# Four weight sums of a feed-forward turn: formed by VectorE instead of GpSimd, in a two-block transformer kernel on one core

## The chip, the core and the metric

The kernel runs on one core of a Trainium2 chip. The metric is device time in microseconds of one execution. The kernel before has a median of 3489.7 us over three runs (3488.18 to 3491.91). All times inside the kernel come from one profiled execution and are counted from the start of its span.

## The reference, cut to what matters

Two blocks run one after the other on 512 tokens of width 1024, in float32. The first block has two layers, each with two feed-forward parts around a mixer and a cross attention; the second has two layers with one feed-forward part each. That makes six feed-forward parts, and the change lies in them alone:

```python
def swiglu(h, w_gate, w_up, w_down):
    return (jax.nn.silu(h @ w_gate) * (h @ w_up)) @ w_down
...
x = x + 0.5 * swiglu(rms_norm(x, ffn1_norm[l]), ffn1_w_gate[l], ffn1_w_up[l], ffn1_w_down[l])
...
h = h + (jax.nn.silu(u @ w_gate[l]) * (u @ w_up[l])) @ w_down[l]
```

The hidden width is 2816, that is 22 tiles of 128 columns.

## The kernel before, in words

Activations lie transposed: 128 channels in the partitions, 512 tokens along the free axis, 8 such blocks. A weight tile is 128 output columns by all 1024 inputs, 128x1024 in SBUF. It is loaded into one of four slots of `raw` (RING = 4). ScalarE rounds it to `w_hi` (`round_weights`, L1080) and VectorE forms the remainder `w_lo` (`rest_of_weights`, L1537). Every product is then three matmuls, hi by hi, hi by lo and lo by hi. A plain tile (`chunk`) is 24 matmuls of 512 columns, L542 to L544. The instruction streams of the engines are written out by hand and joined by semaphores alone: what stands first in an engine's stream is done first, and a wait holds everything behind it on that engine.

A feed-forward part goes through its 22 hidden tiles in three groups of 8, 8 and 6 (`F_GROUPS`). In a group a **turn** handles two hidden tiles, so four weight tiles: tiles n and n+1 (gate and up) as plain chunks, tiles n+2 and n+3 (gate and up) as a fast pair. `fast_pair` splits the two tiles and the activations into halves and forms the four half-size blocks by seven products of 256 columns in place of eight, L583 to L585, 84 matmuls. Four of the products want sums of weight halves: s3 = a11 + a21, s1 = a21 + a22, s2 = s1 + a11, s4 = s2 + a12. The first turn of group 0 is done plainly, tile by tile, and in the very first feed-forward part the whole of group 0. So there are 57 turns with a fast pair. Behind each group come 8 tiles of the down projection.

How the sums are handed on in a turn:

- GpSimd (`fast_sums`, L2257) waits until the sums of the turn before have been split (`s_split`), and until both raw tiles have landed; then it makes the four sums, L2277 to L2280, into `w_sum` and counts `s_made`.
- ScalarE (`fast_pairs`, L1123) waits for `s_made` and rounds all four at once, 128x2048, to `sum_hi`; then come its other steps of the turn.
- VectorE (`rest_of_sums`, L1601) forms `sum_lo` behind the first gate (L1643) of the turn and counts `s_split`.
- TensorE does two products of the fast pair without the sums, then waits for `s_split` before the third.
- SyncE loads the tiles; before tile n+2 it waits for `s_made`, so that no raw half is overwritten before it has been summed (`load_ffn`).

At the start of a feed-forward part VectorE also forms four sums of activations (`summed`, L1609 to L1617) and their remainders (`rest_of_summed`, L1623), and spreads the norm's scale (`split_diag`); the latter is the same in both kernels.

The sums' place in VectorE's turn, before:

```python
m = i + (FAST_PAIRS * fast + FAST_AT[g])
gate(At(n, i), i * 2 + f0)
rest_of_sums(m)
rest_of_weights(At(n, i))
up(At(n + 1, i), i * 2 + f0, i * 2)
rest_of_weights(At(n + 2, i))
fast_gate(At(n + 2, i), m, i * 2 + (f0 + 1))
fast_up(At(n + 3, i), m, i * 2 + (f0 + 1), i * 2 + 1)
```

Of the kernel before, what the change touches and what calls it, by code (L numbers as in the profile page):

```python
# [29 lines left out]
ALU = mybir.AluOpType  # L30
# [10 lines left out]
CH = KT * P  # L41
HC = CH // 2
# [44 lines left out]
F_GROUPS = [(0, 8), (8, 8), (16, 6)]  # L87
F_TILES = F // P
FAST = {0: 0, 3: 1, 4: 2, 7: 3, 9: 4, 11: 5}
FAST_PAIRS = 10  # L90
FAST_AT = [-4, 0, 4, 7]


def quick(q, g):

    return FAST[q] if q in FAST and (q or g) else None

S1, S3, S2, S4 = range(4)
# [15 lines left out]
O_FFN2 = O_WO + 8  # L114
N_L1 = O_FFN2 + N_FFN
O2_OUT = 24
O2_FFN = O2_OUT + 8
# [91 lines left out]
def two_blocks(nc, A, out):  # L209
    ctx = ExitStack()  # L210
    with ctx:
# [7 lines left out]
        raw = sb("raw", [P, RING, CH])  # L219
# [71 lines left out]
        w_sum = view(10752, 4 * HC)  # L291
# [1238 lines left out]
        def _(v):  # L1530
# [62 lines left out]
            def finish(q, k, gain):  # L1593

                v.wait_ge(u_rounded, k + 8 * q + 1)
                rest(tile(u_hi, k), tile(u_lo, k), tile(x, k), col(gain), u_ready)

            def rest_of_sums(m):

                v.wait_ge(s_rounded, m + 1)  # L1600
                tt(sum_lo[:, :], w_sum, f32(sum_hi[:, :]), ALU.subtract).then_inc(s_split, 1)  # L1601
# [32 lines left out]
            def ffn(n, q, f, gain, factor, more=True):  # L1634

                for g, (f0, fn) in enumerate(F_GROUPS):
                    fast = quick(q, g)

                    def gate(p, f_at):
                        if f_at is not None:  # L1640
                            v.wait_ge(f_ready, F_TILES * f + (f_at - 1) + 1)
                        v.wait_ge(tiles, p.no + 1)
                        tt(gate_t, bank[p.slot][:, :], rstd[:, :], ALU.mult).then_inc(taken, 1)  # L1643
# [36 lines left out]
                    if g == 0:  # L1680
# [14 lines left out]
                        if not q:  # L1695
                            tables()
                        up(At(n + 3), 1, 1)
                    with chain.loop(v, 1 if g == 0 else 0, fn // 2, 2 if fast is None else 6) as i:
                        if fast is None:
                            for jj in range(2):  # L1700
                                rest_of_weights(At(n + 2 * jj, i))
                                gate(At(n + 2 * jj, i), i * 2 + (f0 + jj))
                                up(At(n + 2 * jj + 1, i), i * 2 + (f0 + jj), i * 2 + jj)
                        else:
                            m = i + (FAST_PAIRS * fast + FAST_AT[g])
                            gate(At(n, i), i * 2 + f0)
                            rest_of_sums(m)
                            rest_of_weights(At(n, i))
# [4 lines that stand above are left out]
# [31 lines left out]
                    n = n + 8  # L1744
# [477 lines left out]
        def _(pool):  # L2222
# [31 lines left out]
                    chain.done(pool, tt(j_inv, j_var, minus_half[:, 0:NQ], ALU.pow))  # L2254
                tt(inv, var, minus_half[:, 0:NQ], ALU.pow).then_inc(stat_inv, 1)

            def fast_sums(n, q):  # L2257

                fast = FAST[q]
                pool.wait_ge(stat_diag, q + 1)  # L2260

                def part(j):
                    return w_sum[:, j * HC:(j + 1) * HC]

                for g, (f0, fn) in enumerate(F_GROUPS):
                    if quick(q, g) is None:
                        n = n + 2 * fn + 8
                        continue
                    with chain.loop(pool, 1 if g == 0 else 0, fn // 2, 2) as i:
                        p, m = At(n + 2, i), i + (FAST_PAIRS * fast + FAST_AT[g])  # L2270
                        p1 = p.plus(1)
                        a11, a12 = raw[:, p.slot, 0:HC], raw[:, p.slot, HC:CH]
                        a21, a22 = raw[:, p1.slot, 0:HC], raw[:, p1.slot, HC:CH]
                        pool.wait_ge(s_split, m + 1)
                        pool.wait_ge(raw_in[p.slot], (p.turn + 1) * 16)
                        pool.wait_ge(raw_in[p1.slot], (p1.turn + 1) * 16)
                        tt(part(S3), a11, a21, ALU.add)  # L2277
                        chain.done(pool, tt(part(S1), a21, a22, ALU.add))
                        chain.done(pool, tt(part(S2), part(S1), a11, ALU.add))
                        tt(part(S4), part(S2), a12, ALU.add).then_inc(s_made, 1)  # L2280
                    n = n + 2 * fn + 8

            nc.gpsimd.memset(par_in[:, 2 * P:3 * P], 0.0).then_inc(pool_set, 1)
            nc.gpsimd.memset(minus_half, -0.5).then_inc(pool_set, 1)
            nc.gpsimd.memset(half_pi, math.pi / 2).then_inc(pool_set, 1)
# [4 lines left out]
            for l in range(2):  # L2290
                L = L1_AT[l]
                turned = from_slot(L + O_OUT)
                fast_sums(L, 4 * l)
                squares(L + N_FFN - 8, 4 * l + 1)


                r0, n0 = ROPES * l, L + O_MIX
                norm_inv(4 * l + 1)
                for i in range(2):
                    ins = nc.gpsimd.memset(a_pad[i][:, 0:PAD], 0.0)  # L2300
                ins.then_inc(pads, 1)

                for c in range(4, N_IN1):
                    for n in taps_at(c):
                        if n < 2:
                            continue
                        pool.wait_ge(tap_made, MADE * l + n + 1)
                        if n >= 4:
                            pool.wait_ge(tap_added, ADDED * l + n - 3)
                        tt(conv[n % 2], conv[n % 2], tap_t[n % 4], ALU.add).then_inc(tap_added, 1)  # L2310
                pool.wait_ge(taken, n0 + C_Q + RING)
                pool.wait_ge(tap_added, ADDED * (l + 1))
                for c in range(2):
                    g = G_SC + 2 * SC_TAPS * l + c
                    chain.done(pool, ts(yb_t[c], c_pad[c][:, 0:S], col(g), None, ALU.mult))
                    for j in (1, 2):
                        chain.done(pool, ts(sc_t, c_pad[c][:, j:j + S], col(g + 2 * j), None, ALU.mult))
                        chain.done(pool, tt(yb_t[c], yb_t[c], sc_t, ALU.add))
                    tt(yb_t[c], yb_t[c], b_gate[c], ALU.mult).then_inc(y_made, 1)
                    pool.wait_ge(y_made, 2 * l + c + 1)  # L2320
                for c in range(2):
                    pool.wait_ge(ln_cent, 2 * l + c + 1)
                    tt(y_buf[c], conv[c], conv[c], ALU.mult).then_inc(ln_sq, 1)
                pool.wait_ge(ln_v, l + 1)
                tt(ln_inv, ln_var, minus_half[:, 0:NQ], ALU.pow).then_inc(ln_i, 1)

                squares(L + O_OUT, 4 * l + 2)
                norm_inv(4 * l + 2)
                pool.wait_ge(mem_sq, 2 * l + 2)
                chain.done(pool, ts(mem_var, mem_var, 1.0 / D, EPS, ALU.mult, ALU.add))  # L2330
                tt(mem_inv, mem_var, minus_half[:, 0:2], ALU.pow).then_inc(mem_i, 1)
                squares(L + O_WO, 4 * l + 3)
                norm_inv(4 * l + 3)
                fast_sums(L + O_FFN2, 4 * l + 3)
                squares(L + O_FFN2 + N_FFN - 8, 4 * l + 4)
                norm_inv(4 * l + 4)

            for l in range(2):
                L = L2_AT[l]
                turned = from_slot(L + O2_OUT)  # L2340
                if l:
                    norm_inv(8 + 2 * l)
                def power(var_, c, ready, count, e):
                    pool.wait_ge(ready, count)
                    tt(var_[:, c], var_[:, c], minus_half[:, c], ALU.pow).then_inc(e, 1)

                for h in range(2):
                    power(d_var, slice(4 * h, 4 * h + 4), d_var_set, 4 * l + h + 1, d_inv_set)
                power(r_var, slice(0, 8), r_var_set, 2 * l + 1, r_inv_set)
                for h in (2, 3):  # L2350
                    power(d_var, slice(4 * h, 4 * h + 4), d_var_set, 4 * l + h + 1, d_inv_set)
                power(r_var, slice(8, 16), r_var_set, 2 * l + 2, r_inv_set)
                squares(L + O2_OUT, 9 + 2 * l)
                norm_inv(9 + 2 * l)
                fast_sums(L + O2_FFN, 9 + 2 * l)
                if l:
                    n = L + O2_FFN + N_FFN - 8
                    pool.wait_ge(taken, n + RING + 1)
                    clear_sum()
                    for k in range(KT - 1):  # L2360
                        pool.wait_ge(taken, n + k + RING + 1)
                        if k:
                            pool.wait_ge(sq_sum, 8 * 11 + k)
                        add_square(k)
                else:
                    squares(L + O2_FFN + N_FFN - 8, 10)
# [25 lines left out]
```

## Time and profile before

| what | value |
|---|---|
| median of three runs | 3489.7 us (3488.18 to 3491.91) |
| the profiled execution | 3487.0 us, span 3485.2 us |
| TensorE busy, matmuls | 3432.3 us (98%) in 18454 |
| VectorE busy | 2421.6 us (69%) in 3375 |
| ScalarE busy | 1407.1 us (40%) in 2163 |
| GpSimd busy | 959.5 us (28%) in 631 |
| DMA, mean | 93 GB/s |

Busy time is the union of an engine's instructions as the profiler shows them. Matmuls are pipelined and their ends are modelled, so starts are the surer thing to read on TensorE. A line number is that of the kernel before.

### The profile page before, as it was taken

The numbers are of one execution on the slowest core, as the hardware profiler recorded it, in microseconds if no ns is written. First come the engines' busy times: TensorE is split into PE (matmuls) and PEld (weight loads), VectorE is DVE, ScalarE is ACT, GpSimd is POOL, SyncE is SP. The second block draws the span as 40 slices with busy tenths as digits, with TensorE's granted clock in tenths as the row PEclk, the third lists the DMA queues.
The fourth block names the chain that finished last, engine by engine and source line by source line (L and its number), as shares of the span: only waits on it lengthen the run. The fifth ranks groups of instructions, "written<-read, shape, count | busy, mean of one in ns | idle before, by whom it ended". The sixth has DMA issues, their size and how long they took to land.

```text
span 3485.2 us, 51264 instructions
## 1 busy us (share of the span) xinstructions
PE 3432.3 (98%) x18454; PEld 2863.7 (82%) x18454; DVE 2421.6 (69%) x3375; ACT 1407.1 (40%) x2163; POOL 959.5 (28%) x631
## 2 busy tenths in 40 slices
PE   8999999999999999999999999999999999999998
PEld 7888786878888888878687888887888888888887
DVE  6677897468567967779756856765696585567755
ACT  4333365344334433336534433434443343443333
POOL 0112394123112411239412311230322130041213
PEclk9999999999999999999999999999999999999999
DMA  5332432423333333243242333331233333223331
GB/s 159 97 99 88 104 103 67 115 79 91 103 97 90 97 103 98 87 106 103 67 115 80 91 102 97 91 91 55 85 96 97 97 95 86 61 73 108 97 97 61
DMA packets 621280, 324.65 MB, mean 93 GB/s; under 512 B 13488, under 2 KB 616520, under 8 KB 621128
## 3 DMA queue, kind: packets, MB, share of 16 engines
q1 hardware_dynamic: 617096, 317.15, 31.4%
q10 hardware_dynamic: 4032, 5.51, 0.7%
q8 instruction: 91, 1.49, 0.2%
q14 instruction: 61, 0.50, 0.0%
HBM read 314.75 MB, written 2.10 MB: 91 GB/s over the span
## 4 chain that ended last, share of the span: by engine, by line
PE 85%; DVE 6%; issue 5%; ACT 2%; POOL 2%; DMA 0%; ACTq 0%; SPq 0%; DVEq 0%; POOLq 0%
PE bank L544 20%; PE bank L542 20%; PE bank L543 20%; PE bank L583 5%; PE bank L585 5%; PE bank L584 5%; PE bank L696 1%; POOL mem L2310 1%; PE bank L698 1%; PE bank L697 1%; DVE w_lo L1537 1%; PE bank L682 1%; PE bank L900 1%; PE bank L884 1%; PE bank L936 1%
## 5 line engine op out<-in xcount | busy, mean ns | idle before, releaser
L1080 ACT ACTIVATE w_hi<-raw 128x1024 fp32r<-128x1024 f32 x602 | 635.3, 1058 | 1193.3 <-PE bank L544 1181.0
L1537 DVE TENSOR_TENSOR w_lo<-raw,w_hi 128x1024 fp32r<-128x1024 f32 x602 | 838.8, 1395 | 203.0 <-ACT w_hi L1080 202.7
L544 PE MATMUL bank<-u_hi,w_lo 128*128 128x512 f32 x1920 | 763.6, 398 | 0.0
L542 PE MATMUL bank<-u_hi,w_hi 128*128 128x512 f32 x1920 | 761.1, 396 | 1.9 <-DVE mem L1546 1.5
L543 PE MATMUL bank<-u_lo,w_hi 128*128 128x512 f32 x1920 | 756.5, 394 | 0.0
L542 PE MATMUL bank<-h_hi,w_hi 128*128 128x512 f32 (+1 forms) x1568 | 605.9, 386 | 5.6 <-DVE h_lo L1541 4.9
L544 PE MATMUL bank<-h_hi,w_lo 128*128 128x512 f32 (+1 forms) x1568 | 608.9, 388 | 0.0
L543 PE MATMUL bank<-h_lo,w_hi 128*128 128x512 f32 (+1 forms) x1568 | 603.3, 385 | 0.0
L2277 POOL TENSOR_TENSOR mem<-raw 128x512 f32<-128x512 f32 x57 | 105.8, 1855 | 1335.0 <-DMA raw<-in_ffn_w_up 540.3
L542 PEld LDWEIGHTS bank<-u_hi,w_hi 128*128 128x128 f32 x1920 | 360.5, 188 | 91.9 <-issue 6.7
L543 PEld LDWEIGHTS bank<-u_lo,w_hi 128*128 128x128 f32 x1920 | 360.6, 188 | 87.0
L544 PEld LDWEIGHTS bank<-u_hi,w_lo 128*128 128x128 f32 x1920 | 360.4, 188 | 85.2
L1627 DVE SCALAR_TENSOR_TENSOR x<-bank,x 128x512 f32 (+1 forms) x192 | 132.4, 689 | 374.0 <-PE bank L544 373.9
L542 PEld LDWEIGHTS bank<-h_hi,w_hi 128*128 128x128 f32 x1568 | 294.3, 188 | 72.7 <-DVE h_lo L1541 7.5
L543 PEld LDWEIGHTS bank<-h_lo,w_hi 128*128 128x128 f32 x1568 | 294.6, 188 | 67.4 <-issue 0.5
L544 PEld LDWEIGHTS bank<-h_hi,w_lo 128*128 128x128 f32 x1568 | 294.5, 188 | 63.7
L2310 POOL TENSOR_TENSOR mem<-mem,spare 128x512 f32<-128x512 f32 x120 | 169.4, 1446 | 106.9 <-ACT spare L1302 106.5
L583 PE MATMUL bank<-t_hi,sum_hi 128*128 128x256 f32 x684 | 190.4, 278 | 3.4 <-DVE sum_lo L1601 3.4
L584 PE MATMUL bank<-t_lo,sum_hi 128*128 128x256 f32 x684 | 189.4, 277 | 0.0
L585 PE MATMUL bank<-t_hi,sum_lo 128*128 128x256 f32 x684 | 189.3, 277 | 0.0
L2229 POOL TENSOR_TENSOR mem<-mem 128x512 f32<-128x512 f32 x95 | 174.1, 1833 | 7.4
L2228 POOL TENSOR_TENSOR mem<-x 128x512 f32 (+1 forms) x95 | 136.4, 1435 | 87.5 <-DVE x L1627 74.9
(300 smaller groups left out, 5722.1 us busy)
## 6 DMA issues: line engine op xcount, KB each, us to landing
raw<-in_w_in SPq DMA_DIRECT2D x96, 512.0 KB, 3.8
raw<-in_ffn_w_gate SPq DMA_DIRECT2D x88, 512.0 KB, 3.9
raw<-in_ffn_w_up SPq DMA_DIRECT2D x88, 512.0 KB, 3.8
raw<-in_ffn_w_down SPq DMA_DIRECT2D x64, 512.0 KB, 3.9
raw<-in_w_gate SPq DMA_DIRECT2D x44, 512.0 KB, 3.9
raw<-in_w_up SPq DMA_DIRECT2D x44, 512.0 KB, 3.8
raw<-in_w_out SPq DMA_DIRECT2D x32, 512.0 KB, 4.1
raw<-in_xa_wkv SPq DMA_DIRECT2D x32, 512.0 KB, 4.0
```

Source lines behind the costliest of these rows:

```text
L542: mm(o, w_hi[:, s, w], rhs_hi[:, r], start=k == order[0], stop=False)
L543: mm(o, w_hi[:, s, w], rhs_lo[:, r], start=False, stop=False)
L544: ins = mm(o, w_lo[:, s, w], rhs_hi[:, r], start=False, stop=k == order[-1])
L583: mm(o, wh, rh, start=k == 0, stop=False)
L584: mm(o, wh, rl, start=False, stop=False)
L585: ins = mm(o, wl, rh, start=False, stop=k == KT // 2 - 1)
L1080: a(w_hi[:, p.slot, :], raw[:, p.slot, :], ACT.Copy).then_inc(rounded, 1)
L1537: tt(w_lo[:, p.slot, :], raw[:, p.slot, :], f32(w_hi[:, p.slot, :]), ALU.subtract).then_inc(split, 1)
L1627: stt(tile(x, k), bank[p.slot][:, :], factor, tile(x, k), ALU.mult, ALU.add).then_inc(taken, 1)
L2228: chain.done(pool, tt(square, tile(x, k), tile(x, k), ALU.mult))
L2229: tt(sumsq, sumsq, square, ALU.add).then_inc(sq_sum, 1)
L2310: tt(conv[n % 2], conv[n % 2], tap_t[n % 4], ALU.add).then_inc(tap_added, 1)
```

## The change

VectorE makes the four weight sums, as the first thing in each turn, by a new function `weight_sums`; GpSimd's function `fast_sums` and its three calls go. The new function waits for the two raw tiles. It does not wait for `s_split`, as that is counted by VectorE itself earlier in its own stream. `s_made` is still what ScalarE and SyncE wait for. Nothing else is altered.

```diff
+            def weight_sums(p, m):
+
+                p1 = p.plus(1)
+                s1, s3, s2, s4 = (w_sum[:, j * HC:(j + 1) * HC] for j in range(4))
+                a11, a12 = raw[:, p.slot, 0:HC], raw[:, p.slot, HC:CH]
+                a21, a22 = raw[:, p1.slot, 0:HC], raw[:, p1.slot, HC:CH]
+                v.wait_ge(raw_in[p.slot], (p.turn + 1) * 16)
+                v.wait_ge(raw_in[p1.slot], (p1.turn + 1) * 16)
+                tt(s3, a11, a21, ALU.add)
+                chain.done(v, tt(s1, a21, a22, ALU.add))
+                chain.done(v, tt(s2, s1, a11, ALU.add))
+                tt(s4, s2, a12, ALU.add).then_inc(s_made, 1)
...
                             m = i + (FAST_PAIRS * fast + FAST_AT[g])
+                            weight_sums(At(n + 2, i), m)
                             gate(At(n, i), i * 2 + f0)
                             rest_of_sums(m)
...
-            def fast_sums(n, q):
...
-                        pool.wait_ge(s_split, m + 1)
-                        pool.wait_ge(raw_in[p.slot], (p.turn + 1) * 16)
-                        pool.wait_ge(raw_in[p1.slot], (p1.turn + 1) * 16)
-                        tt(part(S3), a11, a21, ALU.add)
-                        chain.done(pool, tt(part(S1), a21, a22, ALU.add))
-                        chain.done(pool, tt(part(S2), part(S1), a11, ALU.add))
-                        tt(part(S4), part(S2), a12, ALU.add).then_inc(s_made, 1)
...
-                fast_sums(L, 4 * l)
...
-                fast_sums(L + O_FFN2, 4 * l + 3)
...
-                fast_sums(L + O2_FFN, 9 + 2 * l)
```

VectorE's stream where a feed-forward part enters its first turn with a fast pair, before. `mem` holds the products, the sums and most temporaries; the row with `bank,rstd` is the gate of tile n.

```order
L1537 TENSOR_TENSOR w_lo<-raw,w_hi 128x1024 [waits rounded]
L1541 SCALAR_TENSOR_TENSOR h_lo<-mem,h_hi 128x512 [waits f_rounded]
L202 UNCONDITIONAL_BRANCH
L202 ISA
L1642 ISA [waits f_ready]
L1643 TENSOR_TENSOR mem<-bank,rstd 128x512 [waits tiles]
L1600 REGISTER_ALU
L1601 TENSOR_TENSOR sum_lo<-mem,sum_hi 128x2048 [waits s_rounded]
```

The same place in the changed kernel, its lines renumbered (L1606 to L1609 are the sums, L1656 the gate, L1614 the remainder of the sums):

```order
L1537 TENSOR_TENSOR w_lo<-raw,w_hi 128x1024 [waits rounded]
L1541 SCALAR_TENSOR_TENSOR h_lo<-mem,h_hi 128x512 [waits f_rounded]
L202 UNCONDITIONAL_BRANCH
L202 ISA
L1605 ISA [waits raw_in3]
L1606 TENSOR_TENSOR mem<-raw 128x512 [waits raw_in0]
L1607 TENSOR_TENSOR mem<-raw 128x512
L196 ISA
L1608 TENSOR_TENSOR mem<-mem,raw 128x512 [waits chain_v]
L196 REGISTER_ALU
L1609 TENSOR_TENSOR mem<-mem,raw 128x512 [waits chain_v]
L1654 ISA
```

Four adds stand ahead of the gate; two of them wait for the add before them.

GpSimd's stream between the norm's power and the loop of the sums, before, in layer 1's second feed-forward part (small 128x4 is that power):

```order
L2255 TENSOR_TENSOR small<-small 128x4 [waits stat_var]
L202 UNCONDITIONAL_BRANCH [waits stat_diag]
L202 ISA
L2275 ISA [waits s_split]
L2277 TENSOR_TENSOR mem<-raw 128x512 [waits raw_in1,raw_in0]
L2278 TENSOR_TENSOR mem<-raw 128x512
L196 ISA
L2279 TENSOR_TENSOR mem<-mem,raw 128x512 [waits chain_p]
L196 REGISTER_ALU
L2280 TENSOR_TENSOR mem<-mem,raw 128x512 [waits chain_p]
```

The same place in the changed kernel:

```order
L2269 TENSOR_TENSOR small<-small 128x4 [waits stat_var]
L2246 MEMSET mem 128x512 [waits taken]
L2253 MEMSET mem 128x512 [waits chain_p]
L202 UNCONDITIONAL_BRANCH [waits chain_p]
L202 ISA
```

The power is now followed at once by the clearing of the sums of squares, which waits for the last group's down projection.

## Rows read from the trace of the kernel before

**Rows 1.** The page's first part: busy time, share of the span, instructions.

```profile
PE 3432.3 (98%) x18454; PEld 2863.7 (82%) x18454; DVE 2421.6 (69%) x3375; ACT 1407.1 (40%) x2163; POOL 959.5 (28%) x631
```

**Rows 2.** Timeline of TensorE, first matmuls of a turn and after it: start, duration (us).

```profile
213.28 0.40 PE L542 MATMUL bank<-u_hi,w_hi 128*128 128x512 f32 x1
...
234.29 0.40 PE L542 MATMUL bank<-h_hi,w_hi 128*128 128x512 f32 x1
```

**Rows 3.** Line L1601: who waited for it (us, times); then one such wait, timeline.

```profile
L1601 DVE TENSOR_TENSOR sum_lo<-mem,sum_hi x57: 2280/2283/2294, 156.7 to 3418.1; 128x2048 fp32r<-128x2048 f32 x57
...
  PE bank L583: 3.4, 5
...
829.93 0.39 PE L583 MATMUL bank<-t_hi,sum_hi 128*128 128x256 f32 x1 [0.84 <-DVE sum_lo L1601]
```

**Rows 4.** Timeline of VectorE at the start of a feed-forward part.

```profile
802.45 1.22 DVE L1609 TENSOR_TENSOR sums<-sums 128x1024 f32<-128x1024 f32 x1
803.71 2.20 DVE L1612 TENSOR_TENSOR sums<-sums 128x1024 f32<-128x1024 f32 x1
805.83 2.31 DVE L1614 TENSOR_TENSOR sums<-sums 128x1024 f32<-128x1024 f32 x1
808.18 2.19 DVE L1617 TENSOR_TENSOR sums<-sums 128x1024 f32<-128x1024 f32 x1
810.29 0.68 DVE L1643 TENSOR_TENSOR mem<-bank,rstd 128x512 f32<-128x512 f32 x1
...
826.12 0.68 DVE L1541 SCALAR_TENSOR_TENSOR h_lo<-mem,h_hi 128x512 fp32r<-128x512 f32 x1
826.95 0.69 DVE L1643 TENSOR_TENSOR mem<-bank,rstd 128x512 f32<-128x512 f32 x1
827.59 2.29 DVE L1601 TENSOR_TENSOR sum_lo<-mem,sum_hi 128x2048 fp32r<-128x2048 f32 x1
```

**Rows 5.** Timeline of ScalarE, the rounding of the sums at that place.

```profile
825.64 1.91 ACT L1123 ACTIVATE sum_hi<-mem 128x2048 fp32r<-128x2048 f32 x1
```

**Rows 6.** GpSimd at that place (timeline); its first sum over the whole run (groups).

```profile
802.96 1.87 POOL L2277 TENSOR_TENSOR mem<-raw 128x512 f32<-128x512 f32 x1 [2.51 <-DVE diag_lo L1571]
...
809.37 2.16 POOL L2280 TENSOR_TENSOR mem<-mem,raw 128x512 f32<-128x512 f32 x1
...
L2277 POOL TENSOR_TENSOR mem<-raw 128x512 f32<-128x512 f32 x57 | 105.8, 1855 | 1335.0 <-DMA raw<-in_ffn_w_up 540.3 <-DVE sum_lo L1601 521.0 <-DMA raw<-in_w_up 261.4
```

**Rows 7.** Timeline of VectorE, L1612 in the first feed-forward part, GpSimd idle.

```profile
131.47 1.22 DVE L1612 TENSOR_TENSOR sums<-sums 128x1024 f32<-128x1024 f32 x1
```

**Rows 8.** Timeline of VectorE in two turns: GpSimd adding (205), GpSimd idle (217, 225).

```profile
205.08 1.67 DVE L1651 TENSOR_TENSOR mem<-mem 128x512 f32<-128x512 f32 x1
...
217.07 0.69 DVE L1541 SCALAR_TENSOR_TENSOR h_lo<-mem,h_hi 128x512 f32 x1
...
225.29 0.68 DVE L1650 SCALAR_TENSOR_TENSOR mem<-mem 128x512 f32<-128x512 f32 x1
226.01 0.69 DVE L1651 TENSOR_TENSOR mem<-mem 128x512 f32<-128x512 f32 x1
226.62 1.22 DVE L1537 TENSOR_TENSOR w_lo<-raw,w_hi 128x1024 fp32r<-128x1024 f32 x1
```

**Rows 9.** Stretches, one turn: us, busy time of each engine, PEclk, DMA share, GB/s.

```profile
213.28:234.29 21.01, 21.01 (x134) 18.82 (x133) 16.28 (x22) 9.28 (x11) 0.00 (x0) 1.00 0.40 117
```

**Rows 10.** ScalarE rounds tile n+2 (timeline); three loads issued together, us to landing.

```profile
207.41 1.05 ACT L1080 ACTIVATE w_hi<-raw 128x1024 fp32r<-128x1024 f32 x1
...
raw<-in_w_in SPq DMA_DIRECT2D x3, 512.0 KB, 5.2
```

**Rows 11.** TensorE's clock: a long wait, the stretch behind it, a shorter wait elsewhere.

```profile
533.74 1.23 PE L791 MATMUL bank<-mem 64*128 64x256 f32 x4 [3.74 <-DVE small L1968]
...
531.80:538.70 6.90, 4.28 (x15) 2.18 (x15) 3.79 (x17) 6.43 (x18) 6.45 (x6) 0.51 0.00 0
...
2305.00:2312.00 7.00, 5.50 (x38) 4.77 (x37) 5.60 (x17) 3.70 (x6) 0.48 (x1) 1.00 0.00 0
```

More of the change, by code:

```diff
@@ L1697, in ffn @@
                         up(At(n + 3), 1, 1)
-                    with chain.loop(v, 1 if g == 0 else 0, fn // 2, 2 if fast is None else 6) as i:
+                    with chain.loop(v, 1 if g == 0 else 0, fn // 2, 2 if fast is None else 8) as i:
                         if fast is None:
@@ L2255, in norm_inv @@
                 tt(inv, var, minus_half[:, 0:NQ], ALU.pow).then_inc(stat_inv, 1)
-            def fast_sums(n, q):
[L2259 to L2273, printed above, removed]
-                        pool.wait_ge(s_split, m + 1)
-                        pool.wait_ge(raw_in[p.slot], (p.turn + 1) * 16)
-                        pool.wait_ge(raw_in[p1.slot], (p1.turn + 1) * 16)
-                        tt(part(S3), a11, a21, ALU.add)
-                        chain.done(pool, tt(part(S1), a21, a22, ALU.add))
-                        chain.done(pool, tt(part(S2), part(S1), a11, ALU.add))
-                        tt(part(S4), part(S2), a12, ALU.add).then_inc(s_made, 1)
-                    n = n + 2 * fn + 8
             nc.gpsimd.memset(par_in[:, 2 * P:3 * P], 0.0).then_inc(pool_set, 1)
```

## The prediction, made before the changed kernel was run

> **What bounds the kernel now.** I read the page first: TensorE is busy for 98% of the span, VectorE for 69%, GpSimd for 28% [rows 1]. Busy matmuls are modelled, so I looked next at starts. A turn with GpSimd at rest, from its first matmul to the first of what follows, takes 21.01 us [rows 2]; in that stretch TensorE is busy for all 21.01 us at full clock, VectorE for 16.28 and ScalarE for 9.28 [rows 9]. It has 48 matmuls of 512 columns and 84 of 256. So inside a turn only TensorE's own stream counts, and whoever else works there is beside it. Then I asked where TensorE waits for the sums at all. Of 57 roundings of the sums, `sum_lo` kept it waiting 5 times, 3.4 us together; one of these is the 0.84 us wait at 829.93 [rows 3]. The five are the first turns with a fast pair in five of the six feed-forward parts, where VectorE comes late out of the norm. In the other 52 turns nobody on TensorE waits for a sum. What the change can give or take on the path therefore lies in these five places, unless it makes a new wait in every turn.
>
> **GpSimd's part, removed.** 57 times four adds; the first of the four lines alone is 105.8 us [rows 6]. Worth nothing by itself: GpSimd is off the path, and mostly waits for VectorE or for a load there.
>
> **VectorE's part, added.** Four adds of 128x512 with both inputs in SBUF. The nearest row is L1651, the same shape: 0.69 us when GpSimd is at rest. A dependent successor starts 0.72 us behind its forerunner (225.29 to 226.01), an independent one 0.61 us (226.01 to 226.62) [rows 8]. The second add depends on nothing, the third and fourth on the add before: 0.61 + 0.72 + 0.72 + 0.69 = **2.74 us** a turn.
>
> **What VectorE gets back.** While GpSimd adds, VectorE's operations with two SBUF inputs stretch: L1651 takes 1.67 us in place of 0.69 [rows 8], L1612 2.20 in place of 1.22 [rows 4, 7]. At the start of a feed-forward part the four activation sums run from 802.45 to 810.29, 7.84 us [rows 4], with GpSimd's four adds beside them from 802.96 on [rows 6]. Undisturbed they are 4 x 1.22 = 4.88 us. So VectorE reaches the gate at 810.29 some **2.96 us** sooner. I take it that this lead is kept down to the turn: the tiles that it reads behind that are finished by TensorE well before, and ScalarE's roundings between (tanh, four of activations) start on VectorE's word and move with it.
>
> **The five places, worked out.** The first turn's gate began at 826.95 [rows 4]. VectorE now stands there at 826.95 - 2.96 = 823.99, makes the four sums, and is done at 823.99 + 2.74 = 826.73. ScalarE began to round the sums at 825.64 [rows 5], as GpSimd had made them by 809.37 + 2.16 = 811.53 [rows 6]; now it can't before 826.73, that is 1.09 us later. VectorE's `sum_lo` starts when that rounding ends (827.55 then, 827.59 for `sum_lo` [rows 4, 5]), so it moves by the same 1.09 us, and TensorE waits for it already. Each of the five waits grows by about 1.1 us: **5 x 1.1 = 5.5 us**. I take the undisturbed prices because no engine reads beside VectorE there any more. Bounds: adds at 0.61 us each throughout give 2.44 us, so 0.8 us a place and 4.0 us in all; 0.2 us more of semaphore and register work for the new waits gives 1.3 and 6.5 us. If the activation sums stayed as slow as they are (some other cause than GpSimd), each place would be late by 1.09 + 2.96 = 4.05 us, 20 us in all. Downward, the most there is to win is all five waits, 3.4 us.
>
> **The other 52 turns, costed at nothing.** Cover: VectorE has 21.01 - 16.28 = 4.73 us idle in an undisturbed turn [rows 9]; 2.74 us and some register work leave nearly 2 us. The order within the turn also holds. `h_lo` of the turn before ends at 217.07 + 0.69, 4.5 us into the turn [rows 8]; the four sums then end near 7.4, ScalarE's rounding of 1.91 near 9.3, `sum_lo` of 2.29 near 11.6. TensorE wants it after the plain chunks and two of the seven products, which is two thirds of the turn's columns, so at about 14. That is 2.4 us of cover. At the first turn of a later group VectorE is freer still. By these rows the 52 turns stand in the sum with 0. The Trainium skill, "Perfetto Trace Analysis", section "Optimizing Scalar/DVE Operations", says that with a saturated VectorE it may make sense to hand some of its work to ScalarE or even GpSimd, so it speaks against this change where VectorE is full; by that rule the sum would be that of rival (b), and the undisturbed turn does not bear it out.
>
> **The loads.** The sums free the raw halves, so tiles n+2 and n+3 of the next turn are now asked for only about 7.4 us into a turn, both at once; before, their sums were done in the turn ahead. ScalarE rounds tile n+2 at 207.41 [rows 10], 15.1 us into a turn that began 21.01 us before 213.28; three loads issued close together landed 5.2 us after issue [rows 10]. So they are there by 13 at the latest, 2 us early. The queue's next load waits for `w_lo` anyway. Nothing.
>
> **The sum.** The profiled execution took 3487.0 us (span 3485.2); with +5.5 it would be 3492.5. It stands 2.7 us below the median of the three runs, 3489.7. On that median the forecast is 3489.7 + 5.5 = **3495.2 us**, slower by 0.16%. A measurement of this kernel can tell about 0.2% from no change, 7.0 us; so I forecast no change that can be told.
>
> **Rivals.** (a) **The five waits don't grow.** If the lead of 2.96 us came out larger, or the sums cheaper, ScalarE would find them made when it comes, and the time stays at 3489.7; if the waits went too, 3486.3. For it: the lead exceeds the price of the sums, 2.96 against 2.74. Against it: ScalarE gains the lead too, and must then wait for sums that used to be made long before. Chance 0.15.
>
> (b) **VectorE becomes the bound of each turn**, which is slower. It does so from the point where a turn costs it more than 21.01 us, 1.96 us over my 19.05. Then every microsecond over costs 57, so half a microsecond over gives 3518. Against it: the adds of GpSimd, which stretched its work, go at the same time. Chance 0.06.
>
> (c) **The clock falls behind the longer wait**, which is slower. After a wait of 3.74 us the granted clock was 0.51 for 6.9 us, the lower of the two levels, 1.2 GHz; a stretch of 7 us with 1.5 us of idle TensorE kept 2.4 GHz [rows 11]. A wait of 0.84 us becomes one of 1.9 us, between the two. If each brought such a fall, half of 6.9 us is lost each time, 17 us in all: 3512. Against it: TensorE is dense on both sides of the wait, and before the fall it had short and scattered work. "TensorE: Matmul & The Clock Gate", Part 1, in the Trainium skill says that the throttled state is the default and that idleness brings it back. By that rule longer waits would cost more than their length; no row here shows it at 1.9 us. Chance 0.07.
>
> (d) **The activation sums stay slow**, or the loads come late: 20 us, 3510. Chance 0.05.
>
> **How the numbers follow.** The forecast has 0.67, with 3493.7 to 3496.2 by the bounds and some 2 us more either way by the spread of the runs. The cases (b), (c) and (d), 0.18 together, lie above 3500 and are left out; case (a) begins at 3486.3 and is taken in from 3488.5. Range 3488.5 to 3500. Slower by over 0.2%, above 3496.7: (b), (c), (d) and a small part of the forecast, 0.22. Faster by over 0.2%, below 3482.7, would want more than all five waits: 0.02. The rest, 0.76, is the same.
>
> **What would show it.** Right: TensorE still starts its turns 21.01 us apart; it waits for `sum_lo` 5 times, 8 to 9 us together, the wait near 830 being 1.9 us; the activation sums take 1.22 us each; GpSimd's busy time falls by some 400 us; VectorE's total hardly moves, as adds come and stretching goes; ScalarE's rounding of the sums is seen to wait for VectorE. Wrong: turns over 21.01 us, or a PEclk below 1 after a first turn, or no longer wait at the five places.

## The result, and the profile after

| | before | after |
|---|---|---|
| median (15 runs each) | 3489.7 us (3487.65 to 3492.13) | 3496.98 us (3493.68 to 3499.23) |
| the profiled execution | 3487.0 us, span 3485.2 | 3493.88 us, span 3492.1 |

The ratio is 1.0019 [1.0013, 1.0026]: 7.3 us more by the medians, 0.21%. The interval lies wholly above 1, so the loss is small but real. The profiled execution of the changed kernel lies 3.1 us below its median, that of before 2.7 us below its own, so the two profiles compare well: 6.9 us more in the changed one.

The page of the changed kernel, first part and three of its groups, in the columns of [rows 1] and [rows 6]:

```profile
PE 3434.0 (98%) x18454; PEld 2866.2 (82%) x18454; DVE 2449.9 (70%) x3603; ACT 1409.0 (40%) x2163; POOL 568.2 (16%) x403
...
L583 PE MATMUL bank<-t_hi,sum_hi 128*128 128x256 f32 x684 | 191.1, 279 | 7.9 <-DVE sum_lo L1614 7.9
L1123 ACT ACTIVATE sum_hi<-mem 128x2048 fp32r<-128x2048 f32 x57 | 109.5, 1921 | 217.7 <-DVE mem L1609 217.7
...
L1614 DVE TENSOR_TENSOR sum_lo<-mem,sum_hi 128x2048 fp32r<-128x2048 f32 x57 | 130.7, 2292 | 76.0 <-ACT sum_hi L1123 76.0
```

GpSimd is 391 us less busy than in [rows 1]; VectorE, which took over 57 times 2.74 = 156 us of adds, only 28 us more. TensorE's wait for `sum_lo` went from 3.4 us [rows 3] to 7.9. New are two waits that come in each of the 57 turns: ScalarE waits for VectorE's last sum, and VectorE for ScalarE's rounding, 1.33 us on average.

VectorE at the start of the part that [rows 4] show (timeline; in the new numbering L1622 to L1630 are the activation sums, L1606 to L1609 the weight sums, L1614 is `sum_lo`, L1656 the gate):

```profile
802.64 1.22 DVE L1622 TENSOR_TENSOR sums<-sums 128x1024 f32<-128x1024 f32 x1
803.89 1.22 DVE L1625 TENSOR_TENSOR sums<-sums 128x1024 f32<-128x1024 f32 x1
805.03 1.22 DVE L1627 TENSOR_TENSOR sums<-sums 128x1024 f32<-128x1024 f32 x1
806.29 1.23 DVE L1630 TENSOR_TENSOR sums<-sums 128x1024 f32<-128x1024 f32 x1
807.43 0.68 DVE L1656 TENSOR_TENSOR mem<-bank,rstd 128x512 f32<-128x512 f32 x1
...
813.12 0.70 DVE L1541 SCALAR_TENSOR_TENSOR h_lo<-mem,h_hi 128x512 fp32r<-128x512 f32 x1 [1.76 <-ACT h_hi L1151]
...
823.27 0.69 DVE L1541 SCALAR_TENSOR_TENSOR h_lo<-mem,h_hi 128x512 fp32r<-128x512 f32 x1
823.87 0.69 DVE L1606 TENSOR_TENSOR mem<-raw 128x512 f32<-128x512 f32 x1
824.47 0.68 DVE L1607 TENSOR_TENSOR mem<-raw 128x512 f32<-128x512 f32 x1
825.19 0.69 DVE L1608 TENSOR_TENSOR mem<-mem,raw 128x512 f32<-128x512 f32 x1
825.92 0.69 DVE L1609 TENSOR_TENSOR mem<-mem,raw 128x512 f32<-128x512 f32 x1
826.53 0.68 DVE L1656 TENSOR_TENSOR mem<-bank,rstd 128x512 f32<-128x512 f32 x1
828.70 2.29 DVE L1614 TENSOR_TENSOR sum_lo<-mem,sum_hi 128x2048 fp32r<-128x2048 f32 x1 [1.49 <-ACT sum_hi L1123]
```

ScalarE and TensorE at the same place:

```profile
826.75 1.92 ACT L1123 ACTIVATE sum_hi<-mem 128x2048 fp32r<-128x2048 f32 x1 [3.86 <-DVE mem L1609]
...
831.05 0.38 PE L583 MATMUL bank<-t_hi,sum_hi 128*128 128x256 f32 x1 [1.76 <-DVE sum_lo L1614]
```

The activation sums take 1.22 us each, and VectorE is through to `h_lo` at 823.27 in place of 826.12. The four weight sums run from 823.87 to 826.61, 2.74 us. Then the chain is as before: rounding, `sum_lo`, TensorE. Its wait grew from 0.84 [rows 3] to 1.76 us.

The other turns are as long as before; the one of [rows 2] takes 21.02 us (timeline of TensorE, then VectorE's `sum_lo` in that turn):

```profile
213.83 0.40 PE L542 MATMUL bank<-u_hi,w_hi 128*128 128x512 f32 x1
...
234.85 0.40 PE L542 MATMUL bank<-h_hi,w_hi 128*128 128x512 f32 x1
```

```profile
222.97 2.29 DVE L1614 TENSOR_TENSOR sum_lo<-mem,sum_hi 128x2048 fp32r<-128x2048 f32 x1 [1.47 <-ACT sum_hi L1123]
```

`sum_lo` ends 11.4 us into this turn, in time for TensorE; the prediction had 11.6.

One thing more happens behind the second of the five waits, which ends at 1191.48 (stretches, columns as in [rows 9]):

```profile
1188.50:1192.00 3.50, 1.77 (x15) 1.56 (x14) 2.86 (x2) 3.01 (x4) 0.00 (x0) 1.00 1.06 282
1192.00:1195.40 3.40, 3.40 (x18) 3.40 (x18) 3.37 (x5) 0.78 (x2) 0.00 (x0) 0.50 0.45 131
1195.40:1200.00 4.60, 4.60 (x41) 4.60 (x41) 4.49 (x9) 1.67 (x3) 0.00 (x0) 1.00 0.45 134
```

For 3.4 us the granted clock is 0.50, the level of 1.2 GHz, half the full rate: some 1.7 us lost. The starts of the same matmuls in the two profiles bear this out: at this place the changed kernel falls 2.5 us behind, at each of the other four, where the clock stayed at 1.00 in this execution, 0.8 to 0.9 us.

So of the 6.9 us between the profiles 7.9 - 3.4 = 4.5 us are the five waits and about 1.7 the fall of the clock. The remaining 0.7 us lies in the start-up and the mixers, where nothing was changed. By the starts of the same matmuls it is the sum of larger pieces of both signs: +2.6 us near 515, -2.1 near 530, -1.3 near 567 and smaller ones. A second profile of the changed kernel (the ninth run below) has these three pieces the other way round against the first, so they vary from one execution to the next.

### The profile page after: what moved, and what is told of

Its sections match the earlier page's. It is cut to its first block, busy times and chain, and to the rows that moved or that the text cites. A ratio compares the mean times of both kernels' runs of the same rounds, so it can differ in the third digit from the quotient of the medians.

```text
span 3492.1 us, 51074 instructions
## 1 busy us (share of the span) xinstructions
PE 3434.0 (98%) x18454; PEld 2866.2 (82%) x18454; DVE 2449.9 (70%) x3603; ACT 1409.0 (40%) x2163; POOL 568.2 (16%) x403
## 3 DMA queue, kind: packets, MB, share of 16 engines
q8 instruction: 91, 1.49, 0.2%
## 4 chain that ended last, share of the span: by engine, by line
PE 87%; DVE 6%; issue 3%; ACT 2%; POOL 1%; DMA 0%; ACTq 0%; DVEq 0%; SPq 0%; POOLq 0%
PE bank L544 20%; PE bank L542 20%; PE bank L543 20%; PE bank L583 5%; PE bank L585 5%; PE bank L584 5%; PE bank L696 1%; PE bank L698 1%; PE bank L697 1%; DVE w_lo L1537 1%; PE bank L682 1%; PE bank L900 1%; POOL mem L2297 1%; PE bank L884 1%; PE bank L936 1%
## 5 line engine op out<-in xcount | busy, mean ns | idle before, releaser
L1537 DVE TENSOR_TENSOR w_lo<-raw,w_hi 128x1024 fp32r<-128x1024 f32 x602 | 787.6, 1310 | 202.5 <-ACT w_hi L1080 201.7
L1123 ACT ACTIVATE sum_hi<-mem 128x2048 fp32r<-128x2048 f32 x57 | 109.5, 1921 | 217.7 <-DVE mem L1609 217.7
L1614 DVE TENSOR_TENSOR sum_lo<-mem,sum_hi 128x2048 fp32r<-128x2048 f32 x57 | 130.7, 2292 | 76.0 <-ACT sum_hi L1123 76.0
```

The lines of the kernel that those rows point to most:

```text
L1123: a(sum_hi[:, :], w_sum, ACT.Copy).then_inc(s_rounded, 1)
L1537: tt(w_lo[:, p.slot, :], raw[:, p.slot, :], f32(w_hi[:, p.slot, :]), ALU.subtract).then_inc(split, 1)
```

## The experiments

**Which turns cost the time.** The first two experiments each give VectorE only some of the sums, and leave the rest with GpSimd. Against the changed kernel (the loop over a group's turns is split in two; `fast_sums` is GpSimd's old function, cut to the turns that VectorE leaves). The diff is that of the first, where GpSimd makes the sums of the first fast turn; the second has True and False exchanged:

```diff
+spans = [(1, 2, False), (2, fn // 2, True)] if first else [(1 if g == 0 else 0, fn // 2, True)]
+for at, to, sums in spans:
...
+    if sums:
         weight_sums(At(n + 2, i), m)
...
+fast_sums(L, 4 * l)
```

> GpSimd makes the sums of the five first turns again, VectorE those of the other 52 turns. Theory (the whole loss lies in the five first turns: waits that grew by 0.9 us each, and clock falls of 1.6 us behind some of them): the five waits are back at 0.84 and 0.45 us, no clock fall behind them, 3489.7 us like the kernel before, within 1.5. Rival (a part is lost in the other 52 turns, by VectorE's adds or by the later loads): it stays slower, 3492 to 3497 us.

> The mirror image: VectorE makes the sums of the five first turns alone, GpSimd those of the other 52. Theory: five waits of 1.3 to 1.8 us as in the changed kernel, a clock fall behind one or two of them, 3496 to 3498 us. Rival (loss in the other turns): 3489.7 to 3494 us.

Measured: the first 3489.66 us, ratio 0.9998 [0.9989, 1.0008]; the second 3497.4 us, 1.002 [1.0011, 1.0029]. Who TensorE waited for in the two (waits: us, times, longest):

```profile
PE bank L583 <- DVE sum_lo L1614: 3.4, 5, 0.9
```

```profile
PE bank L583 <- DVE sum_lo L1614: 8.0, 5, 1.8
```

The 52 later turns on VectorE alone leave time and waits as before; the five first turns alone bring all of the loss. Where the cost lies is thereby shown, and that the 52 turns cost nothing that these runs can tell (the first interval reaches from -3.8 to +2.8 us).

**Making the first turn's sums earlier.** VectorE idles 1.76 us before the `h_lo` at 813.12 above. In the third experiment it makes the first fast turn's sums there, some 12 us sooner; all sums stay with VectorE. The fourth is the kernel before, with GpSimd's first sums held back until the activation sums are made, so that the two no longer run side by side (the very first feed-forward part, where `q` is 0, stays as it was). The third, against the changed kernel, in VectorE's `up`:

```diff
                         rest_of_weights(p)
+                        if between is not None:
+                            weight_sums(*between)
                         v.wait_ge(f_rounded, F_TILES * f + f_at + 1)
```

The fourth, against the kernel before:

```diff
-                pool.wait_ge(stat_diag, q + 1)
+                if q:
+                    pool.wait_ge(t_made, T_COUNT * (fast + 1))
+                else:
+                    pool.wait_ge(stat_diag, q + 1)
```

> As the changed kernel, but the sums of the first turn are made earlier, where VectorE stands idle for 1.76 us before it takes up ScalarE's rounded h_hi. Theory: ScalarE no longer waits for the sums and begins to round them some 2 us before its time in the kernel before, as VectorE keeps 2 of its 3 us of lead; the five waits for sum_lo go, 3.4 us and their restarts, so 3485.5 us, below both kernels; no clock fall in a feed-forward part. Rival (the loss lies in the other turns): waits gone too, but 3489 us or more.

> The kernel before, with GpSimd's sums of a first turn started only when VectorE's four activation sums are made. Theory: the activation sums take 1.22 us each, VectorE's lead of 3 us is there, GpSimd's adds then meet other work of VectorE and give a part of the lead back, but there is an idle 1.76 us to take it up; the five waits go, 3485.5 us. Rival (GpSimd's adds only move the stretching to what comes next): the waits stay at 0.5 to 0.9 us, 3488 to 3490 us.

Measured: 3485.42 us, ratio 0.9988 [0.9979, 0.9997], and 3486.41 us, 0.9991 [0.9982, 1.0000]. TensorE waits for `sum_lo` nowhere in either. VectorE in the third, then ScalarE's rounding of the sums there (timelines):

```profile
812.37 0.68 DVE L1606 TENSOR_TENSOR mem<-raw 128x512 f32<-128x512 f32 x1
...
814.42 0.69 DVE L1609 TENSOR_TENSOR mem<-mem,raw 128x512 f32<-128x512 f32 x1
815.03 0.68 DVE L1541 SCALAR_TENSOR_TENSOR h_lo<-mem,h_hi 128x512 fp32r<-128x512 f32 x1
...
825.88 0.69 DVE L1656 TENSOR_TENSOR mem<-bank,rstd 128x512 f32<-128x512 f32 x1
826.62 2.29 DVE L1614 TENSOR_TENSOR sum_lo<-mem,sum_hi 128x2048 fp32r<-128x2048 f32 x1
...
824.68 1.91 ACT L1123 ACTIVATE sum_hi<-mem 128x2048 fp32r<-128x2048 f32 x1
```

The sums are made by 815.11, so ScalarE no longer waits for them: it rounds them from 824.68 to 826.59, beside VectorE's `h_lo` and gate, and `sum_lo` follows at 826.62 without a wait. The same four adds on the same engine, most of them in its idle time (some 0.8 us of the lead goes), turn +7.3 us into -4.2. This version is faster than both kernels, though than the kernel before by only 0.12%, less than the 0.2% that the prediction asked for.

The fourth shows that the lead was to be had without the change too: with GpSimd silent for the 5 us of the activation sums, the old kernel loses its five waits (its interval of the ratio just reaches 1). GpSimd's adds still stretch what VectorE does next, but that is where VectorE has idle time (VectorE in the fourth, timeline; 0.69 us undisturbed [rows 8]):

```profile
804.58 1.22 DVE L1614 TENSOR_TENSOR sums<-sums 128x1024 f32<-128x1024 f32 x1
...
809.36 1.68 DVE L1651 TENSOR_TENSOR mem<-mem 128x512 f32<-128x512 f32 x1
```

**Is it GpSimd's silence that gives VectorE its lead?** The fifth experiment is the changed kernel, with GpSimd making four adds of constants into a scratch tile beside the activation sums; nothing uses them.

```diff
+            def fast_sums(n, q):
...
+                pool.wait_ge(stat_diag, q + 1)
+                a, b = const[:, C_DIST:C_DIST + S], const[:, C_NEG:C_NEG + S]
+                for j in range(4):
+                    chain.done(pool, tt(square, a, b, ALU.add))
```

> The changed kernel, with four adds of constants on GpSimd beside the activation sums of the five places; their results are used by nobody. Theory (the lead of 3 us came from GpSimd's silence): the activation sums stretch to 2.2 us each again, VectorE is 2 to 3 us later at the first turn, the five waits grow to 4 or 5 us, with a clock fall behind most: 3510 to 3520 us. Rival (the lead has another cause): 3497 us.

Measured: 3520.68 us, just above the range expected, ratio 1.009 [1.0074, 1.0105]. VectorE's activation sums (timeline):

```profile
804.92 1.22 DVE L1622 TENSOR_TENSOR sums<-sums 128x1024 f32<-128x1024 f32 x1
806.18 2.21 DVE L1625 TENSOR_TENSOR sums<-sums 128x1024 f32<-128x1024 f32 x1
808.30 2.31 DVE L1627 TENSOR_TENSOR sums<-sums 128x1024 f32<-128x1024 f32 x1
```

TensorE's waits, then two of the stretches behind them:

```profile
PE bank L583 <- DVE sum_lo L1614: 23.2, 5, 4.8
```

```profile
836.00:839.40 3.40, 3.02 (x14) 3.02 (x15) 3.37 (x6) 0.41 (x1) 0.00 (x0) 0.50 0.44 112
...
2576.80:2583.60 6.80, 5.07 (x23) 5.07 (x24) 6.75 (x8) 3.69 (x6) 0.00 (x0) 0.50 0.65 178
```

The sums stretch as in [rows 4], and each wait is (23.2 - 7.9) / 5 = 3.06 us longer: the lead is GpSimd's silence, and its price is right. At each of these waits of 4.4 to 4.8 us the clock fell. The Trainium skill, "SBUF — State Buffer", section "Who interferes with whom", states that a VectorE instruction with two SBUF inputs contends with a GpSimd instruction that reads SBUF; this run agrees, 1.22 us against 2.21 to 2.31.

**How near is VectorE to being the bound of a turn?** The sixth experiment makes all four sums twice in each turn, the eighth repeats two of them. The sixth:

```diff
                 chain.done(v, tt(s2, s1, a11, ALU.add))
+                chain.done(v, tt(s4, s2, a12, ALU.add))
+                tt(s3, a11, a21, ALU.add)
+                chain.done(v, tt(s1, a21, a22, ALU.add))
+                chain.done(v, tt(s2, s1, a11, ALU.add))
                 tt(s4, s2, a12, ALU.add).then_inc(s_made, 1)
```

The eighth:

```diff
                 chain.done(v, tt(s2, s1, a11, ALU.add))
-                tt(s4, s2, a12, ALU.add).then_inc(s_made, 1)
+                chain.done(v, tt(s4, s2, a12, ALU.add))
+                tt(s3, a11, a21, ALU.add)
+                tt(s1, a21, a22, ALU.add).then_inc(s_made, 1)
```

> The changed kernel, with the four sums of every turn made twice over, 2.8 us more of VectorE a turn. Theory (VectorE has about 2 us left in a turn): a turn costs VectorE some 21.9 us and takes the lead from TensorE, 0.9 us in each of some 50 turns, and the five waits grow by 2.8 us with a clock fall behind each: 3550 to 3570 us, turns over 21.01 us apart. Rival (VectorE has more to spare than that, its waits overlap with the adds): turns stay at 21.01 us and only the five places pay, 3511 to 3520 us.

> The changed kernel, with two of the four adds of every turn made a second time, 1.2 to 1.3 us more of VectorE a turn. Theory (VectorE also stands still for 1.48 us in a turn while ScalarE rounds what it has just summed, so a turn of the changed kernel already takes it some 20.1 us and leaves 0.9 us): turns of 21.3 to 21.5 us where one follows another within a group, 0.3 to 0.5 us more each, and the five waits 1.3 us longer: 3515 to 3530 us. Rival (1.96 us are left, as the idle time alone said): turns stay at 21.01 us, only the five places pay, 3504 to 3511 us.

Measured: 3599.41 us, ratio 1.0317 [1.0301, 1.0333], more than expected; and 3523.9 us, 1.0096 [1.008, 1.0111]. VectorE's own turn is read where it runs behind, from the first sum of one turn to that of the next. The changed kernel, catching up behind a part's first fast turn:

```profile
843.99 0.69 DVE L1606 TENSOR_TENSOR mem<-raw 128x512 f32<-128x512 f32 x1
...
864.08 0.69 DVE L1606 TENSOR_TENSOR mem<-raw 128x512 f32<-128x512 f32 x1
```

Two more adds:

```profile
850.11 0.68 DVE L1606 TENSOR_TENSOR mem<-raw 128x512 f32<-128x512 f32 x1
...
871.54 0.69 DVE L1606 TENSOR_TENSOR mem<-raw 128x512 f32<-128x512 f32 x1
```

Four more:

```profile
860.17 0.69 DVE L1606 TENSOR_TENSOR mem<-raw 128x512 f32<-128x512 f32 x1
...
883.04 0.68 DVE L1606 TENSOR_TENSOR mem<-raw 128x512 f32<-128x512 f32 x1
```

That is 20.09, 21.43 and 22.87 us: the adds go in at full price, 1.34 and 2.78. TensorE needs 21.01. So the changed kernel has 0.92 us to spare in a turn, two more adds are 0.42 us over, four more 1.86. At 57 turns these make 24 and 106 us, and 3521 and 3603 us on top of the changed kernel's 3497, against 3523.9 and 3599.4 measured.

The totals fit, but neither run pays turn by turn, so part of the fit is luck. TensorE's waits with four more adds (us, times, longest):

```profile
PE bank L583 <- DVE sum_lo L1618: 59.3, 31, 4.5
PE bank L542 <- DVE h_lo L1541: 24.5, 17, 2.4
```

Five of the 31 are the first turns, with 4.1 to 4.5 us each; only 26 of the other 52 turns wait, most of them for 1.6 us. The rest comes at the ends of the groups (the 17 waits for `h_lo`) and from falls of the clock. With two more adds most of TensorE's turns stayed at 21.01 us. The waits of that run:

```profile
PE bank L542 <- DVE h_lo L1541: 16.3, 17, 1.6
PE bank L583 <- DVE sum_lo L1616: 14.6, 5, 3.1
```

Its span and mean granted clock, then the stretch behind the first of its five waits (columns as in [rows 9]):

```profile
core 0: 3522.7 us, clock 0.993
...
837.20:840.60 3.40, 3.40 (x16) 3.40 (x17) 3.37 (x5) 0.33 (x1) 0.00 (x0) 0.50 0.43 117
```

VectorE falls behind inside a group, and TensorE meets it at the group's end, where the down projection needs the last `h_lo`: 17 such waits with 16.3 us, where the changed kernel has 6 with 4.8. The five first turns add 14.6 - 7.9 = 6.7 us, and the clock fell for 3.4 us at four of them, against one in the changed kernel's profile: three falls more, some 5 us. These make 23 of the 30.6 us between the spans. The starts of the same matmuls in the two profiles, which also count what the modelled end of a matmul covers of a wait, give 13.7 us for the ends of the groups, 12.8 for the five first turns and what follows them, and 4 us in the mixers, the start-up and the last stretch, where nothing differs. So the time fell in the range given for a reserve of about 0.9 us, and VectorE's turn of 21.43 us fits it, but it is not paid where that expectation put it, in longer turns of TensorE.

**The clock.** The seventh experiment lets TensorE work through a part of each of the five waits: ten matmuls of 256 columns into an unused bank. Nobody waits for them but TensorE itself.

```diff
+                if fill is not None:
+                    pe.wait_ge(rstd_set, fill + 1)
+                    for k in range(10):
+                        mm(bank[7][:, 0:HS], ones_r[:, :], u_hi[:, 0:HS], start=True, stop=True)
                 pe.wait_ge(t_split, T_COUNT * (fast + 1))
```

> The changed kernel, with ten matmuls of 256 columns into a free PSUM bank put in TensorE's way before the wait of each of the five first turns, 1.17 us of the 1.3 to 1.8 us; nobody reads them. Theory (behind the longer wait the clock falls in some places of some executions, 1.6 us each time): the waits shrink to some 0.2 to 0.6 us, no clock fall there, 3494 us, that is 4.4 us of longer waits and nothing else. Rival (the rest has another cause): 3497 us.

It was run a second time beside the changed kernel unaltered, on one chip:

> The changed kernel itself, beside the next one on the same chip. Both theories: 3496 to 3498 us, five waits of 1.3 to 1.8 us.

> The ten matmuls in the five waits once more, beside the changed kernel on the same chip. Theory (clock falls behind the longer waits make up what the waits' own growth leaves): 3494 to 3495 us, 2 to 3 us under the changed kernel, no clock fall behind the five waits. Rival (that difference was the spread of the runs): within 1 us of the changed kernel.

Measured: filled 3494.8 us, ratio 1.0014 [1.0005, 1.0023], and again 3494.9 us, 1.0017 [1.0008, 1.0026]; the changed kernel again 3496.59 us, 1.0019 [1.001, 1.0028]. The first filled run, timeline of TensorE:

```profile
829.74 1.36 PE L615 MATMUL bank<-u_hi,ones_r 128*128 128x256 f32 x10
831.76 0.35 PE L583 MATMUL bank<-t_hi,sum_hi 128*128 128x256 f32 x1 [0.65 <-DVE sum_lo L1620]
```

The same run, stretches around the first two places:

```profile
828.00:840.00 12.00, 11.35 (x91) 10.98 (x91) 10.56 (x13) 5.96 (x8) 0.00 (x0) 1.00 0.63 177
1190.00:1200.00 10.00, 9.36 (x78) 9.10 (x77) 9.89 (x12) 4.39 (x6) 0.00 (x0) 1.00 0.68 191
```

The changed kernel again, stretches behind its first two waits:

```profile
834.30:837.70 3.40, 3.40 (x19) 3.40 (x18) 3.37 (x5) 1.34 (x2) 0.00 (x0) 0.50 0.54 158
...
1196.10:1199.50 3.40, 3.40 (x18) 3.40 (x17) 3.37 (x6) 1.07 (x2) 0.00 (x0) 0.50 0.52 151
```

`sum_lo` is just as late in the filled kernel, but TensorE's idle rest is 0.65 us, and in neither filled profile did the clock fall behind the five waits; in the changed kernel's profiles it fell behind one, then two of them (none in the second experiment's, with the same five waits). All runs taken together, 26 of the changed kernel and 22 filled, the means differ by 1.8 us, with some 1.0 either way. On the one chip that ran both, the medians differ by 1.7 us, between what the theory and its rival expected, and the intervals of the ratios overlap. So the falls behind the waits are shown; that filling a wait prevents them, and their share of about 1.8 us, is indicated and not settled.

## Why the prediction was right, and where it was off

The forecast was 3495.2 us, measured were 3496.98: 1.8 us above it and inside its range. Its line between no change and slower was 0.2%, 3496.7 us: the ratio, 1.0019, lies just under it, the median 0.3 us over it. So "no change that can be told" held only just, and partly by luck: the waits were priced some 1 us too high, the clock was left out with some 1.8 us, and the two errors partly cancel. The loss itself can be told from none, as the interval of the ratio lies above 1.

- **The place** held. All of the loss that can be told is in the five first turns; the first two experiments show it from both sides.
- **The price of the sums**, 2.74 us, is met exactly (823.87 to 826.61). So is the direction of **what VectorE gets back**: the undisturbed 1.22 us each, a lead of 2.96 forecast; counted from the first activation sum, `h_lo` is 3.04 us sooner (from 802.64 to 823.27, against 802.45 to 826.12). The fifth experiment took it away again, at 3.06 us a place.
- **The growth of a wait** was a little over-priced: 4.5 / 5 = 0.9 us in place of 1.09, so the waits are 7.9 us together and not 8 to 9. The sum let the adds begin where the gate had begun, 0.83 us behind `h_lo` [rows 4]; they begin 0.60 us behind it. Those 0.23 us and the 0.08 more of lead came off, and 0.14 went on, as ScalarE starts that much behind the last add.
- **The other 52 turns** cost nothing, as forecast, but the reserve was misjudged. The sum left VectorE 1.96 us in a turn; the rows give 0.92. The sum added 2.74 to the busy time of [rows 9] and forgot the wait that the change itself makes in VectorE's stream: with the sums made just ahead of the gate, `sum_lo` must wait for ScalarE's rounding, up to 1.49 us each time (the other steps of the turn are some 0.4 us shorter when they follow one another closely). The order within the turn did have that rounding in it, and came as forecast. The price of rival (b), 57 us for each microsecond over, comes within 4 us of the totals of the sixth and the eighth experiment, but not by its mechanism, since fewer than 57 turns grew; its point should have been at half the distance. By the Trainium skill, "Perfetto Trace Analysis", section "Optimizing Scalar/DVE Operations", it may make sense to hand on some of the work of a full VectorE, and it warns that GpSimd, which shares a read port with it, might not help. The runs agree with both halves: two more adds in VectorE's turn cost 27 us, and GpSimd's adds beside VectorE's cost 3.06 us a place.
- **Rival (c), the clock**, was set aside with 0.07 as a whole; a part of it came true. It was priced as all five places with half of 6.9 us each. In the three profiles with these five waits it is none, one or two places with some 1.7 us each, and not the same ones each time. The prediction had named a granted clock below 1 behind a first turn as a sign of being wrong; that sign came, for this term alone. This is the term that the sum lacked: 4.5 us of waits and some 1.8 us of clock make 6.3 of the 7.3 us; 1 us stays unplaced, within the interval of the ratio (4.5 to 9.1 us). "TensorE: Matmul & The Clock Gate", Part 1, in the Trainium skill says that idleness brings the throttled state back; the runs agree in that the longer waits cost more than their length in some places.
- **Rivals (a) and (d)** did not happen: the waits grew, the activation sums became fast, and the raw tiles were there.

## What to carry to other kernels

Work moved to an engine with idle time costs what it delays at the one place where that engine is late, so look for the turns in which somebody waits for it (here 5 of 57), and put the work in the idle time ahead of them: there the same four adds, and GpSimd's silence with them, make the kernel 4 us faster instead of 7 us slower. An engine's reserve in a loop is not its idle time: subtract the waits that the new order puts into its own stream, or read its turn where it is catching up. And where two engines contend for reads, see which of the places that they can meet in has time to give: here it was enough to move GpSimd's adds by 5 us.

## What was unexpected of the hardware

Waits of 1.7 to 1.8 us at the first fast turns, with a dense stream of matmuls on both sides, were followed in three of nine cases by 3.4 us at the lower of the clock's two levels (from 1192.0 in one execution, from 834.3 and 1196.1 in another, nowhere in a third). Waits of 2.7 to 3.1 us at the same places (eighth experiment) had such a fall in four of five cases, waits of 4.1 to 4.8 us (fifth and sixth) in ten of ten, five of them 6.8 us long. Waits of 1.3 to 1.4 us had none in six cases, and waits of 0.2 to 0.9 us none in the profiles of the kernel before, the first experiment and the filled ones.
